# Attention steps: the value products move directly in front of the scores two steps on

**Profiler page.** One profiled execution on the slowest core, in us unless ns is written; L12 is line 12 of the kernel. 1 busy time (PEld: TensorE's weight loads), 2 busy tenths in 40 slices (PEclk: granted clock), 3 DMA queues, 4 the chain that ended last, 5 costly groups with the idle time before them and its releaser, 6 DMA issues.

```text
span 2917.3 us, 44880 instructions
## 1 busy us (share of the span) xinstructions
PE 2867.0 (98%) x18304; PEld 2253.9 (77%) x18304; DVE 1538.2 (53%) x2276; ACT 683.4 (23%) x1163; POOL 1659.5 (57%) x1340
## 2 busy tenths in 40 slices
PE   8999999999999999999999999999999999999998
PEld 6766787888877767778888777777777777788886
DVE  7888876555225674453332384565465456372342
ACT  2444212000013442111000133233323333210000
POOL 6434577887765234577767744344434434566764
PEclk9999999999999999999999999999999999999999
DMA  9323553443333112232223321112112212223221
GB/s 308 126 92 131 191 170 109 151 158 133 134 94 88 35 60 69 68 115 94 94 97 105 99 65 62 54 63 68 49 61 68 69 47 72 76 87 101 94 96 63
DMA packets 102373, 285.52 MB, mean 98 GB/s; under 512 B 26030, under 2 KB 37038, under 8 KB 101934
## 3 DMA queue, kind: packets, MB, share of 16 engines
q1 hardware_dynamic: 85280, 274.68, 27.8%
q10 hardware_dynamic: 16910, 8.28, 1.4%
HBM read 280.76 MB, written 6.06 MB: 98 GB/s over the span
## 4 chain that ended last, share of the span: by engine, by line
PE 89%; DVE 7%; issue 1%; ACT 1%; DMA 1%; SPq 0%; ACTq 0%; DVEq 0%; POOL 0%; POOLq 0%
PE ps L338 25%; PE ps L339 23%; PE ps L340 23%; PE ps L1314 3%; PE ps L1134 3%; PE ps L1144 2%; PE ps L1154 2%; DVE first_mod L1629 1%; PE ps L1359 1%; DVE work L1594 1%; PE ps L1456 1%; PE ps L970 1%; DVE hR L1601 1%; PE ps L1436 0%; DVE mg L1714 0%
## 5 line engine op out<-in xcount | busy, mean ns | idle before, releaser
L561 POOL TENSOR_TENSOR wR<-raw,wR 128x512 fp32r<-128x512 f32 (+1 forms) x866 | 1189.6, 1392 | 37.6
L557 POOL CAST wR<-raw 128x1024 fp32r<-128x1024 f32 (+4 forms) x470 | 476.0, 1013 | 1189.0 <-PE ps L340 1054.8
L338 PE MATMUL ps<-hR,wR 128*128 128x512 f32 x2224 | 902.3, 406 | 10.7 <-DVE hR L1650 10.7
L339 PE MATMUL ps<-hR,wR 128*128 128x512 f32 x2224 | 870.4, 391 | 0.0
L340 PE MATMUL ps<-hR,wR 128*128 128x512 f32 x2224 | 869.9, 391 | 0.0
L338 PEld LDWEIGHTS ps<-hR,wR 128*128 128x128 f32 x2224 | 419.3, 189 | 118.1 <-issue 21.3
L340 PEld LDWEIGHTS ps<-hR,wR 128*128 128x128 f32 x2224 | 419.1, 188 | 90.0
L339 PEld LDWEIGHTS ps<-hR,wR 128*128 128x128 f32 x2224 | 419.8, 189 | 83.1 <-issue 4.8
L338 PE MATMUL ps<-act_f,wR 128*128 128x512 f32 x352 | 137.8, 391 | 0.0
L1608 DVE SCALAR_TENSOR_TENSOR xT<-ps,lm,xT 128x512 f32<-128x512 f32 x32 | 24.0, 751 | 215.5 <-PE ps L340 215.4
L340 PE MATMUL ps<-act_f,wR 128*128 128x512 f32 x352 | 137.0, 389 | 0.0
(11 more groups left out here) (373 smaller groups left out, 4171.4 us busy)
## 6 DMA issues: line engine op xcount, KB each, us to landing
raw<-in_weights_dram SPq DMA_DIRECT2D x468, 512.0 KB, 3.3
first_mod<-in_weights_dram SPq DMA_DIRECT2D x16, 512.0 KB, 10.0
raw<-in_weights_dram SPq DMA_DIRECT2D x50, 128.0 KB, 2.4
raw<-in_weights_dram SPq DMA_DIRECT2D x16, 256.0 KB, 3.0
bias_copies<-bias_rows ACTq DMA_DIRECT2D x2, 1905.0 KB, 10.1
bias<-bias_copies ACTq DMA_DIRECT2D x16, 224.0 KB, 6.0
raw<-in_weights_dram SPq DMA_DIRECT2D x8, 384.0 KB, 10.6
xT<-in_x_dram SPq DMA_DIRECT2D x1, 2048.0 KB, 9.4
```

Source lines behind the costliest of these rows:

```text
L338: mm(out, w_hi, r_hi, start=first, stop=False)
L339: mm(out, w_hi, r_lo, start=False, stop=False)
L557: nc.gpsimd.tensor_copy(wR[:, u, 0, 0:cols], raw[:, r % RING, 0:cols]).then_inc(hi_done, 1)
L561: ins = nc.gpsimd.tensor_tensor(wR[:, u, 1, part], raw[:, r % RING, part], wR[:, u, 0, part], ALU.subtract)
```

**Starting point.**

| what | value |
|---|---|
| time, median of three | 2918.0 us |
| the profiled execution: own time / span | 2919.07 us / 2917.3 us |
| busy share PE, DVE, ACT, POOL | 98%, 53%, 23%, 57% |
| granted TensorE clock | 0.996 |
| value products L1154 | 1024 instructions, 70.0 us busy |
| transposes of probabilities L1144 | 512 instructions, 69.0 us busy |
| scores L1134 | 256 instructions, 60.1 + 30.1 us busy |
| dense matmuls, start to start inside a run | 0.23 us |

**Task.**

```python
proj = h @ w_in
o_na = neighborhood_attention(qa, ka, va, na_rpb)
o_mla = blocked_attention(q_full, k_full, v_b, (MLA_NOPE + MLA_ROPE) ** -0.5)
o_gqa = blocked_attention(q_c, k_c, v_c, GQA_HEAD_DIM ** -0.5)
merged = (jax.nn.sigmoid(ga) * (o_na @ w_br_na)
          + jax.nn.sigmoid(gb) * (o_mla @ w_br_mla)
          + jax.nn.sigmoid(gc) * (o_gqa @ w_br_gqa))
...
s = jnp.einsum('bqkgd,bskd->bkgqs', qi, k) * scale     # in each attention
p = jax.nn.softmax(s, axis=-1)
o = jnp.einsum('bkgqs,bskd->bqkgd', p, v)
```

**Patch.**

`times_v` of step s-2 is issued in front of `scores` of step s; before, `times_v` of step s-1 was issued behind the first portion of fills of step s. `outputs` moves one step later with it on VectorE, at the same place behind the probabilities. Around the first MLA step the old order is kept once, so that all GQA outputs are made by then.

```diff
                 for s in range(STEPS_ATT):
                     f1, f2, f3 = fills(s)
+                    if s > 1 and s - 1 != MLA:
+                        times_v(s - 2)
                     scores(s)
                     if s:
                         turn_probs(s - 1)
                     fill(f1)
+                    if s == MLA:
+                        times_v(s - 1)
                     if s:
-                        times_v(s - 1)
                         for p, _ in ENDS[s - 1]:
                             if PRODS[p][0] == "in" and PRODS[p][1] in NORMS:
                                 sum_tile(PRODS[p][1])
...
                     fill(f2)
                     fill(f3)
+                times_v(STEPS_ATT - 2)
                 turn_probs(STEPS_ATT - 1)
                 fill(3)
                 times_v(STEPS_ATT - 1)
...
                     between(s)
                     weights_of(s)
-                    if s:
+                    if s > 1 and s - 1 != MLA:
+                        outputs(s - 2)
+                    if s == MLA:
                         outputs(s - 1)
                     behind(s)
...
+                outputs(STEPS_ATT - 2)
                 outputs(STEPS_ATT - 1)
```

**Effect.** Change in run time: +1.2%.

The changed kernel took 2953.76 us (median, 2953.37 to 2957.11) against 2918.35 us: a ratio of 1.0123 with a 95% interval of 1.0105 to 1.0141. It is 35 us slower, where 10 us were forecast; the time lies above the forecast range.

A forecast was written before the change was run, and what follows sets the result against it. TensorE, busy 98% of the span, was taken to bound the kernel. Losses of 19 us (17 from rotation steps, 2 from special steps) less 9 us gain made about 10 us slower: 2927 us, range 2911 to 2938.

The forecast's parts named there:

- the ring and its length: GQA steps with a rotation: value products wait for the previous outputs, closing a 9.2 us ring against 7.44 us now.
- the gain: Attention steps that TensorE bounds: joining two visits saves about 0.2 us each, 9 us in all, perhaps 15.
- the 46 steps of the forecast: Attention steps that TensorE bounds, some 46 of 62, each to save about 0.2 us.
- what was taken off for old waits: Steps with a rotation: 7.8 us that scores wait for probabilities already, subtracted from the 25 us loss.
- 25 less 7.8, or 17: Middle third, seven rotation steps per layer: 14 x 1.8 us lost, less 7.8 us of existing waits.
- steps without a rotation stay bound by TensorE: Steps without a rotation need about 6.5 us for the ring; long first- and last-third steps stay TensorE-bound too.
- two special steps: The short step before the last third and the step with an early gate product: perhaps 2 us more loss.

**Why the prediction was wrong: right ring, three costs missed.**

**The main cause.** The value products, put in front of the scores, wait for VectorE to copy the outputs of the step before out of their one PSUM bank, and VectorE does so right behind the probabilities; the scores, and so the next maxima, wait with them, which closes a ring through both engines. TensorE waited 33.2 us for this in the changed kernel and never before. Giving the value products two banks in turn, with everything else as in the change, brought the time from 2953.8 to 2926.5 us; issuing the scores first brought it to 2927.7 us; making the outputs ahead of the probabilities 2926.8 us. Three different ways of opening the ring give back the same 26 to 27 us of 35. Part of that is time at half clock, which fell too, so that the wait and what it brings with it are priced together.

**Right: the ring and its length.** The forecast was 9.2 us for a GQA step with a rotation on VectorE, against 7.44 us that TensorE needed before. The trace after has 9.19 to 9.22 us in three such steps of layer 1. With three of the four rotation operations left out in eight of these steps, they took 7.22 to 7.36 us in layer 1 and the kernel 20 us less, while the same cut in the kernel before brought 1.5 us, no more than the error of its measurement. VectorE was busy only 52% of the span; what counted was its order between two scores, not its load.

**Right in size, wrong in extent: the gain.** Each step left the dense products twice, for the scores and for the value products; joining the two visits was to give 0.2 us per step. GQA steps without any wait took 7.22 instead of 7.44 us, 0.22 less. But the MLA steps gained nothing, 12.02 us before and 12.03 after. The cost of a visit hangs on the shape of the tile, not on being a visit. This is an MLA step of the changed kernel:

```profile
1173.74 0.39 PE L339 MATMUL ps<-oT,wR 128*128 128x512 f32 x1
1173.96 0.39 PE L340 MATMUL ps<-oT,wR 128*128 128x512 f32 x1
1174.28 1.09 PE L1154 MATMUL ps<-pT,vt 128*64 128x128 f32 x16
1175.31 1.98 PE L1134 MATMUL ps<-pj 96*128 96x512 f32 x4
1177.13 1.04 PE L1144 MATMUL ps<-ident,prob 128*128 128x128 f32 x8
```

And this one of the kernel before:

```profile
1151.09 0.39 PE L340 MATMUL ps<-oT,wR 128*128 128x512 f32 x1
1151.32 1.88 PE L1134 MATMUL ps<-pj 96*128 96x512 f32 x4
1153.04 1.04 PE L1144 MATMUL ps<-ident,prob 128*128 128x128 f32 x8
```

From dense products to value products (128 rows by 64 columns) the start comes after 0.32 us; to scores of 96 rows after 0.23, the ordinary distance. In MLA the scores never paid for an entry, so there was none to save; scores right behind value products took 1.82 us to the transposes, those behind dense products 1.72, so the exit from the value products is still paid there. In the GQA steps, where scores have 64 rows, both visits had paid (0.32 us from a dense product to the scores too). The Trainium skill, page TensorEngine Tiling (Array Packing), section Key Properties, says that changing the tiling mode drains TensorE. The trace agrees in that there is a price: 0.32 instead of 0.23 us on entering a 64-wide tile, nothing on 96 rows. The 16 MLA steps aside, the gain is at most about 46 x 0.22 = 10 us, an estimate (neighbourhood steps without a wait gained 0.1 to 0.2). That this is close to the 9 us forecast is partly luck: the 46 steps of the forecast were those not slowed by a rotation, MLA steps among them.

**Wrong: what was taken off for old waits.** The forecast took 7.8 us off the loss, read as time that scores already waited for probabilities. That view counts the queue of weight loads and the queue of matmuls, 6.1 and 1.7 us, and the former is hidden behind running matmuls. Only 1.7 us were there to be taken off. The 14 steps with a rotation grew by 23.7 us in all, where the forecast had 25 less 7.8, or 17; without the subtraction it would have been nearly right. The same holds after: that view gives 78.4 us for the value products where matmuls waited 33.2 and weight loads 45.3.

**Wrong: "steps without a rotation stay bound by TensorE".** The forecast gave every step without a rotation a ring of about 6.5 us, shorter than TensorE's work. That held for steps with nothing more on VectorE, as steps 21 and 22 at 7.22 us, but not for the others, and this is the step that failed most. For the 48 steps without a rotation the forecast had a gain of 9 us less 2 at two special steps, so 7 us less; they grew by 12.1 us. That is 19 of the 25 us that the forecast fell short. Their own waits for outputs came to 9.6 of the 33.2 us: 4.0 in neighbourhood steps 2 to 4, 2.5 in GQA step 9, where VectorE makes a norm in front of the probabilities, 2.2 in the short last GQA step, which the forecast had, and 0.9 in the first MLA step. The other 23.6 us lie in steps with a rotation. All of the gate waits below fell in these 48 steps as well, and four of the six half-clock stretches below lay wholly or partly in them.

**Missed: the cover that the old place gave.** In the steps with a gate product, a dense product waits until VectorE has read its bank into the gate accumulator, and VectorE does that behind the probabilities. The value products in the middle of the step used to keep TensorE at work for 1.03 us meanwhile. With them gone from there, these waits rose from 2.9 to 8.6 us. They stayed at 8.6 with two banks and with the scores first, so they belong to the new place of the value products, not to the wait for the outputs; a step with such a product in layer 1 takes 8.98 us even with two banks, 8.15 before. Layer 0 pays most: its three waits are 2.0 to 2.2 us each (1.0 to 1.1 before, one of them then for a weight tile), those of layer 1 0.8 us each (0.3 before). In layer 0 another VectorE operation of 1.21 us stands in front of the gate accumulator, as in step 12 of the changed kernel:

```profile
205.26 1.21 DVE L1563 CUSTOM_DVE_ANT_0 raw<-raw,cs 128x1024 f32<-128x1024 f32 x1
...
206.40 0.68 DVE L1704 SCALAR_TENSOR_TENSOR mgacc<-sq,ps 128x512 f32<-128x512 f32 x1
```

This comes from rows; no run restored the cover alone.

**Missed: the clock.** Inside the attention the granted clock was 1.00 throughout before. After the change six stretches of about 3.4 us ran at half of it, 1.2 instead of 2.4 GHz. Each began within about a microsecond after TensorE had waited 1.9 to 3.2 us, four of them after a wait for outputs and two, in layer 0, after a wait for the gate accumulator. The clock stands three columns from the right end:

```profile
1026.10:1029.10 3.00, 3.00 (x9) 1.50 (x10) 0.94 (x3) 0.00 (x0) 0.00 (x0) 0.50 0.15 44
1053.40:1056.40 3.00, 3.00 (x15) 1.17 (x12) 0.00 (x0) 0.00 (x0) 0.00 (x0) 0.50 0.02 5
1090.90:1093.90 3.00, 3.00 (x11) 1.48 (x10) 0.83 (x3) 0.00 (x0) 0.00 (x0) 0.50 0.00 0
1108.10:1111.10 3.00, 2.96 (x29) 2.03 (x29) 0.74 (x2) 0.18 (x1) 1.88 (x2) 1.00 0.11 12
```

The second stretch in the timeline of PE:

```profile
1052.80 1.57 PE L1154 MATMUL ps<-pT,vt 128*64 128x128 f32 x16 [1.88 <-DVE oT L1853]
1054.30 2.08 PE L1134 MATMUL ps<-pj 64*128 64x512 f32 x4
1056.31 1.25 PE L1144 MATMUL ps<-ident,prob 128*128 128x128 f32 x8
1057.31 0.48 PE L338 MATMUL ps<-hR,wR 128*128 128x512 f32 x1
```

From value products to dense products it takes 4.51 us; behind another wait of the same 1.88 us, at 1072.10 us, where the clock did not fall, 2.94 us. That is 1.57 us, and six times that an estimate of 9 us. Not every such wait brings a fall: waits of 1.9 us stand in front of both. The Trainium skill, page TensorE: Matmul & The Clock Gate, section Part 1: The HAM clock gate, says that a throttled clock is TensorE's default and activity releases it. The trace agrees on the two levels, 0.50 and 1.00, and on idleness coming first.

**The sum again.** 33.2 of waits for outputs, 5.7 more for the gate accumulator and 9.4 of half clock, less 2.7 of waits that went (1.7 for probabilities, 1.0 for a weight tile) and 10.1 of gain from joining, is 35.5 us; the attention steps grew by 35.8. The waits are read from the traces; the price of the half clock and the gain are each one measured difference times a count, so the agreement to 0.3 us is closer than the terms are known. The kernels with the ring opened are still 8 to 9 us above the kernel before, and their traces show where: in layer 0. Beside the kernel before, the attention steps of layer 1 are longer by 2.0 us with two banks, 1.3 with the outputs ahead of the probabilities and 0.4 with the scores first; those of layer 0 by 11.0, 5.6 and 9.0 us. In layer 0 they ran 10.2, 6.8 and 17.1 us at half clock, in layer 1 never; at 1.57 us for each 3.4 us that is an estimate of 5, 3 and 8 us. These stretches too began behind waits, of 1.4 to 2.2 us, for the gate accumulator or for probabilities; with the scores first, for one, behind this one:

```profile
224.57 0.66 PE L338 MATMUL ps<-oT,wR 128*64 128x512 f32 x1 [2.22 <-DVE mgacc L1704]
```

The rest is in the waits themselves (gate 5.7 to 8.6 us, scores for probabilities 3.9 to 5.1, with two banks also 6.5 for outputs), less the gain. What stays open is the share of each: no run took them apart.

**What to carry to other kernels.**

Before moving a matmul to the front of a step, write down every wait it brings and follow each to the engine that ends it: a wait on a small copy (0.6 us) became the slowest link because the copy stands behind a chain that starts with this very step's scores. Do this for every kind of step, not only for the one with the longest chain: here most of the miss lay in the others. A buffer of its own, or the urgent work issued first, took back three quarters of the loss. And look at what the moved work covered at its old place: the products behind it now reach their own waits a microsecond earlier.

**What the runs showed of the hardware.**

Entering a 64-row or 64-column tile from dense 128x128 products costs TensorE about 0.09 us (0.32 against 0.23), entering a 96-row one nothing. Behind waits of 1.9 to 3.2 us in the changed kernel, and of 1.4 to 2.2 us in those with the ring opened, the granted clock halved for about 3.4 us in some places and not in others. Where the two cases could be compared behind the same wait of 1.88 us, the price was 1.57 us, nearly as much as the wait itself.
